# Prompt attention in 64-row and 64-column tiles, with feature-major value products

## The chip, the cores and the metric

The kernel runs on one core of one Trainium2 chip. The time is that of one execution on the device in microseconds (us), the median of three. A core has TensorE (PE, with its weight loads PEld), VectorE (DVE), ScalarE (ACT), GpSimd (POOL) and SyncE (SP, which issues DMAs). They run side by side and meet through semaphores. Matrix products leave TensorE into PSUM, eight banks of 512 float32 values in each of 128 partitions; all else lies in SBUF.

## The reference

One inference step of a decoder layer, for a prompt of 1024 rows and a group of eight sample sequences: half an FFN, a mixing part, half an FFN. The mixing part has two kinds of attention. The parts that are touched here belong to the prompt and are, cut short:

```
# differential attention: 4 heads, two components c of 64 features each, values of 128
s = einsum('bthcd,bshcd->bhcts', q, k) * HD**-0.5 - slopes * dist
p = masked_softmax(s, valid)
a = p[:, :, 0] - lam * p[:, :, 1]
o_diff = einsum('bhts,bshe->bthe', a, v)

# NSA: 8 query heads in 2 KV groups of 4, 64 features
#   c: 16 compressed blocks; s: selected blocks of 64 keys; w: a window of 512 keys
o_c = masked_softmax(q . ck  - slopes*dist_c) @ cv
o_s = masked_softmax(q . k_s - slopes*dist_s) @ v_s
o_w = masked_softmax(q . k_w - slopes*dist_w) @ v_w
o_nsa = g[..., 0:1] * o_c + g[..., 1:2] * o_s + g[..., 2:3] * o_w    # sigmoid gates
```

With 1024 prompt rows there are 16 blocks of 64 keys and all 16 are selected, so the selected branch is causal attention over all keys. `merge` then multiplies both outputs by up-projections, for which they must stand feature-major (features on partitions).

## The kernel before

One program in stages, each a block in which the five engines run lists of their own. The work of the prompt is cut into eight tiles of 128 rows (TILES = 8); tile i needs (i + 1) blocks of 128 keys.

`prompt_diff` runs four heads, two in each round of a hardware loop, eight tiles each: 16 beats and two more to drain. Each tile has two components. q lies in SBUF twice, once with rows 64 to 127 zeroed and once with rows 0 to 63 zeroed, so that a product over all 128 rows gives one component's scores. Component 0's scores go to PSUM banks 0 and 1, component 1's to banks 2 and 3. VectorE adds the bias and finds the negated maximum in one pass (L804), ScalarE takes the exponential and its sum (L841), VectorE combines the components: reciprocal (L814), component 0 times its 1/sum (L816), 1/sum times -lambda (L817), a fused multiply and add (L820). TensorE turns the result into banks 4 and 5 (L766), ScalarE copies it out (L848), TensorE multiplies it by the values into bank 6 or 7 (L774), ScalarE copies that (L853). The order of TensorE in beat u is: scores of component 0 of tile u, transposes of tile u-2, scores of component 1 of tile u, values of tile u-2. VectorE's is: reduction of component 0 of tile u, combine of tile u-1, reduction of component 1 of tile u.

`prompt_nsa` runs four query groups g, for each both KV heads j one after the other, eight tiles for each: 64 beats (`all_beats`). The selected branch plays the part of component 0 (banks 0 and 1) and window and compressed together that of component 1 (banks 2 and 3). q again is padded with zeros to 128 rows. TensorE turns the probabilities into banks 4 and 5, ScalarE copies the selected ones (L2005), VectorE the window ones (L1940, L1941). The value products are row-major: the turned probabilities are the stationary operand, all 128 columns of v the moving one (both KV heads' 64 columns, of which one half is used). VectorE multiplies the three branches by gate times 1/sum and adds them into o_n (L1951 to L1959). `turn_outputs` later turns o_n and od feature-major and splits each into a high and a low half for the next product (`hi` on ScalarE, `lo` on VectorE, L2092).

What sets the order is written out by hand: the loop over beats in each engine's list, and semaphores between the engines. The wait `pe.wait_ge(biased[c], ...)` in `scores` holds a component's two banks until VectorE has read them.

## Time and profile before

| | us |
|---|---|
| median of three runs | 4256.79 (4253.44 to 4258.2) |
| span of the profiled execution | 4247.0 |
| median less that span | 9.8 |
| prompt_diff, 2482.8 to 2636.0 | 153.2 |
| prompt_nsa, 2636.8 to 3041.2 | 404.4 |
| turn_outputs, 3041.6 to 3068.9 | 27.3 |

The span runs from the first to the last instruction. The profiled execution has no time of its own beside its span, so the 9.8 us are the difference to the median. The rest of the span belongs to the FFNs, the projection, the sample group's attention and the merge. Over the whole span TensorE is busy 85%, VectorE 35%, ScalarE 25%, GpSimd 9%, with a mean granted TensorE clock of 0.929 of 2.4 GHz. "Busy" of TensorE includes the modelled end of each matmul, so the start of the next one is the better mark of its pace.

### The profile page before, as it was taken

To read this page: it belongs to the slowest core of one execution; us is meant where nothing else is said; L and a number is where in the kernel's file an instruction comes from. 1 tells how busy PE (TensorE), PEld (TensorE's weight loads), DVE (VectorE), ACT (ScalarE), POOL (GpSimd) and SP (SyncE) were. 2 spreads that over 40 slices of the span, in tenths; PEclk is the share of its full clock that TensorE was granted. 3 is DMA by queue.
4 is the path that set the end of the run, shared out by engine and by line. 5 is a ranking of instruction groups with operands and counts; after the bars stand their busy time and mean duration, and the time that the engine had idled before them with its cause. 6 is when DMAs were issued, how large, how long until landed. Compare 5 with 4: busy or idle time off the path is not lost. (4 is left out here: it accounts for less than half of the span.)

```text
span 4247.0 us, 65977 instructions
## 1 busy us (share of the span) xinstructions
PE 3621.8 (85%) x24514; PEld 3322.3 (78%) x24514; DVE 1500.9 (35%) x3250; ACT 1081.8 (25%) x2124; POOL 374.9 (9%) x507
## 2 busy tenths in 40 slices
PE   4999999948999539968888877999788399999995
PEld 3999999938999539956665655777688299999994
DVE  5333333270111010024444445555631623232335
ACT  2212121121111010014433345444422321212122
POOL 1000000021000011013232300000000300000001
PEclk7999999978999869979998979999899699999997
DMA  2111111004433363248887711000053111111111
GB/s 78 40 49 40 49 40 46 28 0 133 121 92 92 138 209 119 89 159 312 303 303 287 283 56 40 6 6 6 20 157 114 30 40 41 44 44 44 40 44 42
DMA packets 293885, 401.78 MB, mean 95 GB/s; under 512 B 50197, under 2 KB 222614, under 8 KB 293638
## 3 DMA queue, kind: packets, MB, share of 16 engines
q1 hardware_dynamic: 255654, 309.55, 22.6%
q0 software_dynamic: 24368, 79.26, 5.3%
q10 hardware_dynamic: 13680, 10.72, 0.8%
q8 instruction: 93, 1.52, 0.1%
q14 instruction: 90, 0.74, 0.1%
HBM read 356.17 MB, written 47.27 MB: 95 GB/s over the span
## 5 line engine op out<-in xcount | busy, mean ns | idle before, releaser
L423 PE MATMUL ps<-f_hh,f_wh 128*128 128x364 f32 x2112 | 697.0, 330 | 81.7 <-DVE f_wl L368 81.7
L423 PE MATMUL ps<-f_hl,f_wh 128*128 128x364 f32 x2112 | 696.9, 330 | 0.0
L423 PE MATMUL ps<-f_hh,f_wl 128*128 128x364 f32 x2112 | 696.5, 330 | 0.0
L423 PEld LDWEIGHTS ps<-f_hh,f_wh 128*128 128x128 f32 x2112 | 398.4, 189 | 83.0 <-issue 83.0
L423 PEld LDWEIGHTS ps<-f_hl,f_wh 128*128 128x128 f32 x2112 | 399.0, 189 | 0.0
L423 PEld LDWEIGHTS ps<-f_hh,f_wl 128*128 128x128 f32 x2112 | 398.9, 189 | 0.0
L573 PE MATMUL ps<-pj_hh,pj_wh 128*128 128x364 f32 (+1 forms) x936 | 309.0, 330 | 52.3 <-DVE pj_wl L558 52.3
L443 PE MATMUL ps<-f_uh,f_wl 128*128 128x364 f32 x1056 | 348.6, 330 | 0.0
L443 PE MATMUL ps<-f_ul,f_wh 128*128 128x364 f32 x1056 | 346.6, 328 | 0.0
L443 PE MATMUL ps<-f_uh,f_wh 128*128 128x364 f32 x1056 | 345.9, 328 | 0.0
L368 DVE TENSOR_TENSOR f_wl<-f_raw,f_wh 128x1024 fp32r<-128x1024 f32 x132 | 157.2, 1220 | 506.0 <-ACT f_wh L342 484.6
L398 DVE TENSOR_TENSOR f_f<-ps,f_f 128x1092 f32<-128x1092 f32 x176 | 228.1, 1296 | 267.7 <-PE ps L443 267.7
L573 PE MATMUL ps<-pj_hl,pj_wh 128*128 128x364 f32 (+1 forms) x936 | 309.0, 330 | 0.0
L573 PE MATMUL ps<-pj_hh,pj_wl 128*128 128x364 f32 (+1 forms) x936 | 308.9, 330 | 0.0
L948 PE MATMUL ps<-pages,w 128*128 128x96 f32 x1536 | 257.0, 344 | 41.0 <-DMA cp_b<-cmp_b 41.0
L948 PEld LDWEIGHTS ps<-pages,w 128*128 128x128 f32 x1536 | 256.1, 209 | 41.3 <-issue 41.1
L342 ACT ACTIVATE f_wh<-f_raw 128x1024 fp32r<-128x1024 f32 x132 | 134.6, 1053 | 410.0 <-PE ps L443 408.8
L573 PEld LDWEIGHTS ps<-pj_hh,pj_wh 128*128 128x128 f32 (+1 forms) x936 | 174.8, 187 | 54.4 <-DVE pj_wl L558 52.9
L443 PEld LDWEIGHTS ps<-f_ul,f_wh 128*128 128x128 f32 x1056 | 199.1, 189 | 0.0
L443 PEld LDWEIGHTS ps<-f_uh,f_wl 128*128 128x128 f32 x1056 | 199.0, 188 | 0.0
L443 PEld LDWEIGHTS ps<-f_uh,f_wh 128*128 128x128 f32 x1056 | 198.4, 188 | 0.0
L558 DVE TENSOR_TENSOR pj_wl<-pj_raw,pj_wh 128x1024 fp32r<-128x1024 f32 x39 | 47.8, 1225 | 423.6 <-ACT pj_wh L536 423.6
(360 smaller groups left out, 5620.3 us busy)
## 6 DMA issues: line engine op xcount, KB each, us to landing
dpage<-cache_diff_kv SPq DMA_DIRECT2D x256, 512.0 KB, 7.4
f_raw<-ffn_w SPq DMA_DIRECT2D x132, 512.0 KB, 4.2
npage<-cache_nsa_kv POOLq DMA_DIRECT2D x256, 128.0 KB, 5.7
z_scratch<-pj_z POOLq DMA_DIRECT2D x38, 546.0 KB
pj_raw<-w_in SPq DMA_DIRECT2D x38, 512.0 KB, 4.2
pages<-cache_nsa_kv SPq DMA_DIRECT2D x96, 128.0 KB, 4.2
pages<-cache_nsa_kv POOLq DMA_DIRECT2D x80, 128.0 KB, 5.5
pages<-cache_nsa_kv ACTq DMA_DIRECT2D x80, 128.0 KB, 5.2
```

The costliest lines, as they stand in the source:

```text
L342: act.activation(wh[:, j % 3, :], raw[:, j % 3, :], ACT.Copy).then_inc(w_high, 1)
L368: dve.tensor_tensor(wl[:, j % 3, :], raw[:, j % 3, :], wh[:, j % 3, :].bitcast(F32), ALU.subtract).then_inc(w_split, 1)
L398: dve.tensor_tensor(acc, G.ps[:, s:s + NCH, 0:CH], acc, ALU.add).then_inc(down_added[o % 2], 1)
L423: last = pe.matmul(G.ps[:, s + c, 0:CH], w[a][:, j % 3, k * P:(k + 1) * P], h[b][:, k, c * CH:(c + 1) * CH], start=(k == 0 and n == 0), st ...
L443: last = pe.matmul(G.ps[:, s + c, 0:CH], w[a][:, (4 + m) % 3, o * P:(o + 1) * P], uu[b][:, m, c * CH:(c + 1) * CH], start=(m == 0 and n == ...
L558: dve.tensor_tensor(wl[:, j, :], raw[:, j, :], wh[:, j, :].bitcast(F32), ALU.subtract).then_inc(w_split[j], 1)
L573: last = pe.matmul(G.ps[0:cols, 3 * j + c, 0:CH], w[a][:, j, k * cols:(k + 1) * cols], h[b][:, k, c * CH:(c + 1) * CH], start=(k == 0 and ...
L948: mm = pe.matmul(G.ps[:, kind, 0:chunk * KVH], w1[:, kind, d, :], pages[:, c, :, kind, :, d], start=(d == 0), stop=(d == HD - 1))
```

## The change

In `prompt_diff` q is kept once, component 0 in rows 0 to 63 and component 1 in rows 64 to 127, and a score is made by two matmuls of 64 rows, one for each component, next to each other in the list. Both components' scores of a tile now wait for both reductions of the tile before. The hardware loop is written out: 32 beats and two more. VectorE does both reductions and then the combine; the multiplication by 1/sum of component 0 is gone from it, and ScalarE applies it when it copies the output.

In `prompt_nsa` one beat takes both KV heads, with the same pairs of 64 rows; selected and window scores share banks 0 to 3 one after the other. Transposes come in units of up to four blocks that alternate between banks 4 and 5; ScalarE copies the even units, VectorE the odd ones. The value products are feature-major: 64 columns of v are stationary, the turned probabilities move, and the two heads fill the two halves of the partitions. Gate times 1/sum is spread to 128 x 384 by VectorE, turned by TensorE (three transposes), and multiplied with the three products in one VectorE instruction; GpSimd adds the branches. After eight tiles ScalarE and VectorE write the high and low halves at once. The bias tables are made by GpSimd rather than ScalarE. `turn_outputs` keeps only od's half.

```diff
-        q, k, v = sb("q", [P, 2, 2, SEQ]), sb("k", [P, 2, SEQ]), sb("v", [P, 2, TILES, VD])
+        q, k, v = sb("q", [P, 2, SEQ]), sb("k", [P, 2, SEQ]), sb("v", [P, 2, TILES, VD])
...
+            def scores(u):
+                i, h = u % TILES, u // TILES
+                n = keys_of(u)
+                if i == 0:
+                    pe.wait_ge(q_scaled, h + 1)
+                wait(pe, biased[1], u)
                 for n0 in range(0, n, 512):
                     m = min(512, n - n0)
-                    last = pe.matmul(G.ps[:, 2 * c + n0 // 512, 0:m], q[:, j, c, i * P:(i + 1) * P], k[:, j, n0:n0 + m],
-                                     start=True, stop=True)
-                last.then_inc(s_ready[c], 1)
-
-            def turn(g, u):
-                pe.wait_ge(combined, g * U + u + 1)
-                pe.wait_ge(t_copied, g * U + u)
+                    for c in range(2):
+                        half = slice(c * HD, (c + 1) * HD)
+                        last = pe.matmul(G.ps[:, 2 * c + n0 // 512, 0:m], q[half, h % 2, i * P:(i + 1) * P], k[half, h % 2, n0:n0 + m],
+                                         start=True, stop=True)
+                last.then_inc(s_ready, 1)
...
+            for b in range(U + 2):
+                if b >= 2:
+                    turn(b - 2)
+                if b < U:
+                    scores(b)
+                if b >= 2:
+                    values(b - 2)
...
-                dve.tensor_scalar(p0, p0, inv[:, u % 4, 0:1], None, ALU.mult).then_inc(scaled, 1)
...
+                for c in range(2):
+                    dve.wait_ge(exped[c], u + 1)
+                dve.reciprocal(inv[:, s, :], total[:, s, :]).then_inc(inverted, 1)
+                dve.wait_ge(inverted, u + 1)
+                dve.scalar_tensor_tensor(ratio[:, s:s + 1], total[:, s, 0:1], inv[:, s, 1:2], G.nlam[:], ALU.mult, ALU.mult).then_inc(weighed, 1)
+                dve.wait_ge(weighed, u + 1)
+                dve.scalar_tensor_tensor(p0, p1, ratio[:, s:s + 1], p0, ALU.mult, ALU.add).then_inc(combined, 1)
+
+            for b in range(U + 1):
+                if b < U:
+                    negated_scores(b)
+                if b >= 1:
+                    combine(b - 1)
...
+                act.activation(G.od[:, i, h * VD:(h + 1) * VD], G.ps[:, 6 + u % 2, 0:VD], ACT.Copy, scale=inv[:, u % 4, 0:1]).then_inc(o_copied, 1)
...
+        def s_turns(u):
+
+            i = u % TILES
+            return [(j, t, min(4, i + 1 - t)) for j in range(2) for t in range(0, i + 1, 4)]
+
+        def w_turns(u):
+
+            slots = wide(u)[0] // P + 1
+            return [(j, t, min(4, slots - t)) for j in range(2) for t in range(0, slots, 4)]
+
+        def turns(u):
+            return len(s_turns(u)) + len(w_turns(u)) + 1
...
+            def tables(g):
+
+                wait(pool, w_biased, 2 * (g - 1) * TILES)
+                for j in range(2):
+                    slope = G.slopes[:, DIFF_H + j * GRP + g:DIFF_H + j * GRP + g + 1]
+                    for dst, src in ((bias_s, G.causal), (bias_w, G.causal_w), (bias_c, G.causal_c)):
+                        pool.tensor_scalar(dst[:, g % 2, j, :], src[:], slope, 1.0, ALU.mult, ALU.mult).then_inc(bias_made, 1)
...
+            def selected_scores(u):
+                g, i = u // TILES, u % TILES
+                n = keys_of(u)
+                if i == 0:
+                    pe.wait_ge(q_scaled, g + 1)
+                wait(pe, w_biased, 2 * u)
                 for n0 in range(0, n, 512):
                     m = min(512, n - n0)
-                    last = pe.matmul(G.ps[:, 2 * c + n0 // 512, 0:m], queries, k[:, c, first + n0:first + n0 + m], start=True, stop=True)
-                if c == 1:
-
-                    last = pe.matmul(G.ps[:, 3, P:P + NCB], queries, G.ckT[:, NB, :].rearrange("d (a c) -> d c a", c=2), start=True, stop=True)
-                last.then_inc(s_ready[c], 1)
-
-            def turn(g, u, c):
-                pe.wait_ge(exped[c], g * U + u + 1)
-
-                wait(pe, t_copied[1 - c], g * U + u + c)
-                count = (u % TILES + 1) if c == 0 else wide(u)[0] // P
-                src = (probs_s, probs_w)[c]
+                    for j in range(2):
+                        half = slice(j * HD, (j + 1) * HD)
+                        last = pe.matmul(G.ps[:, 2 * j + n0 // 512, 0:m], q[half, g % 2, i * P:(i + 1) * P], k[half, 0, n0:n0 + m],
+                                         start=True, stop=True)
+                last.then_inc(s_scored, 1)
...
+            def free_bank(n):
+                wait(pe, t_copied[n % 2], n // 2)
+
+            def turn_selected(u):
+                pe.wait_ge(s_exped, 2 * u + 2)
+                for x, (j, t0, count) in enumerate(s_turns(u)):
+                    n = s_turn(u, x)
+                    free_bank(n)
+                    for t in range(count):
+                        last = pe.transpose(G.ps[:, 4 + n % 2, t * P:(t + 1) * P], probs_s[:, u % RING_P, j, (t0 + t) * P:(t0 + t + 1) * P], G.ident[:])
+                    last.then_inc(t_ready[n % 2], 1)
...
+                for t in range(i + 1):
+                    for j in range(2):
+                        half = slice(j * HD, (j + 1) * HD)
+                        last = pe.matmul(G.ps[half, 6 + u % 2, P:2 * P], v[:, 0, t, half], sT[:, u % 2, j, t * P:(t + 1) * P], start=(t == 0), stop=(t == i))
...
+            for b in range(U + 2):
+                if b >= 2:
+                    turn_selected(b - 2)
+                if b < U:
+                    selected_scores(b)
+                if b >= 2:
+                    turn_window(b - 2)
+                    turn_weights(b - 2)
+                    selected_values(b - 2)
+                if b < U:
+                    window_scores(b)
+                if b >= 2:
+                    window_values(b - 2)
...
+            def shares(u):
+                g, i, s = u // TILES, u % TILES, u % 2
+                dve.wait_ge(w_exped, 2 * u + 2)
+                dve.wait_ge(s_exped, 2 * u + 2)
+                dve.reciprocal(inv[:, s, :, :], total[:, u % 4, :, :]).then_inc(inverted, 1)
+                dve.wait_ge(inverted, u + 1)
+                if u >= 2:
+                    n = weight_turn(u - 2)
+                    dve.wait_ge(t_ready[n % 2], n // 2 + 1)
+                gate = G.gates_t[:, i, :].rearrange("p (j g k o) -> p g k j o", j=KVH, g=GRP, o=1)[:, g, :, :, :]
+                dve.tensor_tensor(share[:, s, :, :].rearrange("p k (j d) -> p k j d", j=KVH),
+                                  inv[:, s, :, :].rearrange("p k (j o) -> p k j o", o=1).to_broadcast([P, 3, KVH, HD]),
+                                  gate.to_broadcast([P, 3, KVH, HD]), ALU.mult).then_inc(shared, 1)
+
+            def weigh(u):
+                n = weight_turn(u)
+                dve.wait_ge(w_valued, u + 1)
+                dve.wait_ge(t_copied[n % 2], n // 2 + 1)
+                dve.tensor_tensor(weight_rows[:, u % 2, :], G.ps[:, 6 + u % 2, 0:3 * P], weight_rows[:, u % 2, :], ALU.mult).then_inc(weighed, 1)
...
+            scale(0)
+            for b in range(U + 4):
+                if 2 <= b < U + 2:
+                    copy_selected(dve, 1, b - 2, copy)
+                if b < U:
+                    selected(b)
+                if 2 <= b < U + 2:
+                    copy_window(dve, 1, b - 2, copy)
+                if b < U:
+                    window_and_compressed(b)
+                if 1 <= b < U + 1:
+                    shares(b - 1)
+                if 3 <= b < U + 3:
+                    weigh(b - 3)
+                if b % TILES == TILES // 2 and b + TILES // 2 < U:
+                    scale(b // TILES + 1)
+                if b >= TILES + 3 and b % TILES == 3:
+                    low_of(b // TILES - 1)
...
+            for b in range(U + 4):
+                if 2 <= b < U + 2:
+                    copy_selected(act, 0, b - 2, copy)
+                if b < U:
+                    selected(b)
+                if 2 <= b < U + 2:
+                    copy_window(act, 0, b - 2, copy)
+                if b < U:
+                    window_and_compressed(b)
...
-            for n in range(4):
-                hi(n)
```

Three places in the order. First TensorE in prompt_diff, around the last tile (1024 keys) of a head; ps is PSUM, L758 scores, L766 transposes, L774 values. Before:

```order
L758 MATMUL ps<-pd_k,pd_q 128x512
L758 MATMUL ps<-pd_k,pd_q 128x384
L766 MATMUL ps<-ident,pd_probs 128x128 x5
L758 MATMUL ps<-pd_k,pd_q 128x512
L758 MATMUL ps<-pd_k,pd_q 128x384
L774 MATMUL ps<-pd_v,pd_aT 128x128 x5
L755 REGISTER_ALU
L758 MATMUL ps<-pd_k,pd_q 128x512 x2
L766 MATMUL ps<-ident,pd_probs 128x128 x6
L758 MATMUL ps<-pd_k,pd_q 128x512 x2
L774 MATMUL ps<-pd_v,pd_aT 128x128 x6
```

and after, where L766 and L774 are the same steps:

```order
L766 MATMUL ps<-ident,pd_probs 128x128 x5
L758 MATMUL ps<-pd_k,pd_q 128x512 x2
L758 MATMUL ps<-pd_k,pd_q 128x384 x2
L774 MATMUL ps<-pd_v,pd_aT 128x128 x5
L766 MATMUL ps<-ident,pd_probs 128x128 x6
L758 MATMUL ps<-pd_k,pd_q 128x512 x4
L774 MATMUL ps<-pd_v,pd_aT 128x128 x6
L766 MATMUL ps<-ident,pd_probs 128x128 x7
```

Component 0's scores of the last tile, which stood ahead of the six transposes, now stand with component 1's behind them.

Second, VectorE at the same tile; L804 (after: L799) is the reduction of one component. Before:

```order
L803 MEMSET pd_carrier 128x1
L804 ISA pd_probs,pd_nmax<-ps,pd_bias 128x1024
L804 ISA pd_nmax 128x1
L814 RECIPROCAL pd_inv<-pd_total 128x2
L816 TENSOR_SCALAR pd_probs<-pd_probs,pd_inv 128x896
L817 TENSOR_TENSOR pd_inv<-pd_inv,nlam 128x1
L820 SCALAR_TENSOR_TENSOR pd_probs<-pd_probs,pd_inv 128x896
L803 MEMSET pd_carrier 128x1
L804 ISA pd_probs,pd_nmax<-ps,pd_bias 128x1024
L804 ISA pd_nmax 128x1
```

and after:

```order
L798 MEMSET pd_carrier 128x1
L799 ISA pd_probs,pd_nmax<-ps,pd_bias 128x1024
L799 ISA pd_nmax 128x1
L798 MEMSET pd_carrier 128x1
L799 ISA pd_probs,pd_nmax<-ps,pd_bias 128x1024
L799 ISA pd_nmax 128x1
L809 RECIPROCAL pd_inv<-pd_total 128x2
L811 SCALAR_TENSOR_TENSOR pd_ratio<-pd_total,pd_inv,nlam 128x1
L813 SCALAR_TENSOR_TENSOR pd_probs<-pd_probs,pd_ratio 128x896
```

The combine moved behind the second reduction, and the multiplication L816 is gone.

Third, TensorE in prompt_nsa, one beat; before, L1863 and L1865 are transposes, L1850 and L1853 scores, L1875 to L1881 values, all of one KV head:

```order
L1863 MATMUL ps<-ident,pn_probs_s 128x128 x4
L1850 MATMUL ps<-pn_k,pn_q 128x512
L1850 MATMUL ps<-pn_k,pn_q 128x256
L1863 MATMUL ps<-ident,pn_probs_w 128x128 x4
L1865 MATMUL ps<-ident,pn_probs_w 64x128
L1875 MATMUL ps<-pn_v,pn_sT 128x128 x4
L1850 MATMUL ps<-pn_k,pn_q 128x512
L1850 MATMUL ps<-pn_k,pn_q 128x128
L1853 MATMUL ps<-ckT,pn_q 128x64
L1879 MATMUL ps<-pn_v,pn_wT 128x128 x4
L1881 MATMUL ps<-cv,pn_wT 128x128
```

and after, one beat of both heads, with the scores of the last tile (L1883 selected, L1896 and L1900 window and compressed), the transposes of a tile of six blocks (L1913, L1924, L1926, L1935 for the weights) and its values (L1950, L1959):

```order
L1913 MATMUL ps<-ident,pn_probs_s 128x128 x12
L1883 MATMUL ps<-pn_k,pn_q 128x512 x4
L1924 MATMUL ps<-ident,pn_probs_w 128x128 x5
L1926 MATMUL ps<-ident,pn_probs_w 64x128
L1924 MATMUL ps<-ident,pn_probs_w 128x128 x5
L1926 MATMUL ps<-ident,pn_probs_w 64x128
L1935 MATMUL ps<-ident,pn_share 128x128 x3
L1950 MATMUL ps<-pn_sT,pn_v 64x128 x12
L1896 MATMUL ps<-pn_k,pn_q 128x512 x2
L1896 MATMUL ps<-pn_k,pn_q 128x128 x2
L1900 MATMUL ps<-ckT,pn_q 128x64 x2
L1959 MATMUL ps<-pn_wT,pn_v 64x128 x10
```

The scores of the window moved behind the values of the selected branch, and a beat holds the work of both heads.

## Rows read from the trace of the kernel before

**Rows 1.** Stretches: us, busy PE, PEld, DVE, ACT, POOL, clock, DMA, GB/s.
```profile
2482.80:2636.00 153.20, 125.68 (x624) 87.83 (x624) 99.23 (x324) 80.96 (x196) 3.60 (x2) 0.91 0.15 41
2636.80:3041.20 404.40, 359.01 (x2288) 280.19 (x2288) 228.94 (x1040) 182.17 (x472) 1.81 (x1) 0.98 0.04 11
3041.60:3068.90 27.30, 11.62 (x66) 10.32 (x66) 26.65 (x25) 11.70 (x21) 0.25 (x4) 0.69 0.00 1
1800.00:1900.00 100.00, 58.77 (x406) 51.47 (x405) 19.40 (x86) 11.43 (x24) 13.71 (x26) 0.74 0.42 129
```

**Rows 2.** Timeline of TensorE, prompt stages: start, us, operation, count, idle before.
```profile
2492.04 4.58 PE L758 MATMUL ps<-pd_k,pd_q 128*128 128x128 f32 x10 [17.07 <-DVE pd_q L798]
...
2548.28 1.88 PE L758 MATMUL ps<-pd_k,pd_q 128*128 128x512 f32 x4
2550.00 0.82 PE L766 MATMUL ps<-ident,pd_probs 128*128 128x128 f32 x6
...
2648.31 1.19 PE L1850 MATMUL ps<-pn_k,pn_q 128*128 128x128 f32 x4 [12.98 <-DVE pn_q L1911]
...
2845.11 1.95 PE L1875 MATMUL ps<-pn_v,pn_sT 128*128 128x128 f32 x16
2846.90 0.60 PE L1850 MATMUL ps<-pn_k,pn_q 128*128 128x256 f32 x2
```

**Rows 3.** Timeline of TensorE in the sample group's attention.
```profile
2007.46 1.06 PE L1467 MATMUL ps<-dpage,sa_pdT 128*32 128x128 f32 x32
2008.45 0.66 PE L1474 MATMUL ps<-npage,sa_pnT 128*64 128x128 f32 x8
2009.04 0.65 PE L1404 MATMUL ps<-ident,sa_window 128*128 128x128 f32 x4
...
2013.68 1.93 PE L1467 MATMUL ps<-dpage,sa_pdT 128*32 128x128 f32 x32 [0.54 <-DVE sa_pnT L1620]
...
2027.76 1.07 PE L1421 MATMUL ps<-sa_kT,sa_qd 128*32 128x512 f32 x8
2028.64 0.61 PE L1428 MATMUL ps<-sa_kT,sa_qn 128*32 128x256 f32 x8
```

**Rows 4.** Groups, VectorE in prompt_diff: busy us, mean ns | idle before.
```profile
L804 DVE CUSTOM_DVE_ANT_0 pd_probs<-ps,pd_bias 128x1024 f32<-128x1024 f32 x8 | 9.8, 1220 | 3.4 <-issue 3.4
L814 DVE RECIPROCAL pd_inv<-pd_total 128x2 f32<-128x2 f32 x32 | 5.2, 162 | 3.8 <-ACT pd_probs L841 3.7
L820 DVE SCALAR_TENSOR_TENSOR pd_probs<-pd_probs,pd_inv 128x1024 f32<-128x1024 f32 x4 | 5.1, 1285 | 0.4
L804 DVE CUSTOM_DVE_ANT_0 pd_probs<-ps,pd_bias 128x128 f32<-128x128 f32 x8 | 2.3, 286 | 3.5 <-issue 3.2
L820 DVE SCALAR_TENSOR_TENSOR pd_probs<-pd_probs,pd_inv 128x128 f32<-128x128 f32 x4 | 1.4, 351 | 0.4
```

**Rows 5.** Groups of instructions in prompt_nsa.
```profile
L1906 DVE CUSTOM_DVE_ANT_0 pn_probs_w<-ps,pn_bias_w 128x640 f32<-128x640 f32 x32 | 26.2, 820 | 32.5 <-issue 32.5
L1997 ACT ACTIVATE pn_probs_w<-pn_probs_w,pn_least 128x64 f32<-128x64 f32 x64 | 21.3, 332 | 0.0
L1906 DVE CUSTOM_DVE_ANT_0 pn_probs_w<-ps,pn_bias_c 128x64 f32<-128x64 f32 x64 | 14.0, 220 | 0.0
L1997 ACT ACTIVATE pn_probs_s<-pn_probs_s,pn_least 128x1024 f32<-128x1024 f32 x8 | 9.2, 1148 | 18.6 <-DVE pn_least L1906 18.6
L2005 ACT ACTIVATE pn_sT<-ps 128x512 f32<-128x512 f32 x8 | 4.6, 574 | 0.0
L1825 POOL MEMSET pn_q<- 128x2048 f32 x1 | 1.8, 1809 | 150.3 <-POOLq L55 150.3
```

**Rows 6.** Timeline of VectorE in turn_outputs.
```profile
3060.55 2.48 DVE L2092 TENSOR_TENSOR onl<-ps,onh 128x512 fp32r<-128x512 f32 x4
```

**Rows 7.** Stretches, two neighbours in the sample group's attention.
```profile
2009.93:2013.34 3.41, 1.42 (x14) 0.80 (x14) 0.74 (x2) 1.97 (x7) 1.78 (x4) 1.00 0.88 257
2013.34:2016.75 3.41, 3.07 (x41) 2.26 (x42) 0.64 (x4) 0.64 (x3) 0.38 (x1) 0.50 1.00 360
```

More of the change, by code:

```diff
@@ L865 @@
+            table(0)
+            for b in range(U + 3):
+                if 2 <= b < U + 2:
+                    copy_t(b - 2)
+                if b < U:
+                    exps(b)
+                if b >= 3:
+                    copy_o(b - 3)
+                if b % TILES == 3 and b + TILES < U:
+                    table(b // TILES + 1)
 PAGE = 128
@@ L1815, in is_last, with wait, keys_of @@
-        def is_last(g):
-            return isinstance(g, int) and g == GRP - 1
+        def wait(eng, s, value):
+            if value > 0:
+                eng.wait_ge(s, value)
+        def keys_of(u):
+            return (u % TILES + 1) * P
         def wide(u):
@@ new lines, in _, with join @@
+        @block.gpsimd
+        def _(pool):
+            def tables(g):
[4 more added lines that the diff above has]
+                        pool.tensor_scalar(dst[:, g % 2, j, :], src[:], slope, 1.0, ALU.mult, ALU.mult).then_inc(bias_made, 1)
+            def join(u):
+                g, i = u // TILES, u % TILES
+                out = o_t[:, i * P:(i + 1) * P]
+                pool.wait_ge(weighed, u + 1)
+                if i == 0:
+                    wait(pool, low, g)
+                pool.tensor_tensor(out, weight_rows[:, u % 2, 0:P], weight_rows[:, u % 2, P:2 * P], ALU.add).then_inc(added, 1)
+                pool.wait_ge(added, u + 1)
+                pool.tensor_tensor(out, out, weight_rows[:, u % 2, 2 * P:3 * P], ALU.add).then_inc(summed, 1)
+            tables(0)
+            tables(1)
+            for u in range(U):
+                join(u)
+                if u % TILES == 0 and TILES <= u < U - TILES:
+                    tables(u // TILES + 1)
@@ new lines, in turn_weights, with all_copied @@
+            def turn_weights(u):
+                n = weight_turn(u)
+                free_bank(n)
+                pe.wait_ge(shared, u + 1)
+                for branch in range(3):
+                    last = pe.transpose(G.ps[:, 4 + n % 2, branch * P:(branch + 1) * P],
+                                        share[:, u % 2, branch, :], G.ident[:])
+                last.then_inc(t_ready[n % 2], 1)
+            def all_copied(n):
+                pe.wait_ge(t_copied[n % 2], n // 2 + 1)
+                wait(pe, t_copied[1 - n % 2], (n + 1) // 2)
@@ L1880, in values @@
                                   start=(t == 0), stop=(t == count - 1))
-                    pe.matmul(G.ps[:, 6 + u % 2, 0:P], wT[0:NCB, u % 2, count * P:(count + 1) * P], G.cv[:, NB, :],
-                              start=True, stop=True).then_inc(valued, 1)
+                for j in range(2):
+                    half = slice(j * HD, (j + 1) * HD)
+                    last = pe.matmul(G.ps[half, 6 + u % 2, 0:P], G.cv[0:NCB, NB, half], wT[0:NCB, u % 2, j, count * P:(count + 1) * P], start=True, stop=True)
@@ L1884, in _ @@
+                last.then_inc(w_valued, 1)
             pe.wait_ge(kv_in, 64)
[L1885 to L1897 removed]
@@ L1961, in _ @@
-            dve.wait_ge(q_cleared, 1)
-            scale(0, 0)
-            def beat(g, u):
-                now, two, three = back(g, u, 0), back(g, u, 2), back(g, u, 3)
-                if now:
-                    selected(*now)
-                if two:
-                    copy_t(*two)
-                if now:
-                    window_and_compressed(*now)
-                if three:
-                    combine(*three)
-                if u == TILES // 2:
-                    scale(g, 1)
-                if u == TILES + TILES // 2 and not is_last(g):
-                    scale(g + 1, 0)
@@ L2022, in _, with copy, exp, selected @@
-            all_beats(act, beat)
+            def copy(dst, src):
+                return act.activation(dst, src, ACT.Copy)
+            def exp(u, x, at, j):
+                return act.activation(x, x, ACT.Exp, bias=least[:, u % 4, at, j:j + 1], scale=-1.0, accum_out=total[:, u % 4, at, j:j + 1])
+            def selected(u):
+                wait(act, shared, u - 3)
+                for j in range(2):
+                    act.wait_ge(s_biased, 2 * u + j + 1)
+                    exp(u, probs_s[:, u % RING_P, j, 0:keys_of(u)], 1, j).then_inc(s_exped, 1)
```

489 lines of the change are left out of this document (209 added, 280 removed).

## The prediction, made before the changed kernel was run

> **What bounds the kernel now.** I read the stages first. The change touches three of them, one after the other, 585 us of the 4247.0 us span [rows 1]: prompt_diff 153 us, prompt_nsa 404 us, turn_outputs 27 us. Each row gives the length, then the busy time of TensorE, weight loads, VectorE, ScalarE and GpSimd, then the granted clock of TensorE. In prompt_nsa TensorE is busy 359 of 404 us at a clock of 0.98 of 2.4 GHz: it is the bound. In prompt_diff it is busy 82% at 0.91, in turns with VectorE. In turn_outputs VectorE fills 26.65 of 27.3 us.
>
> Next, TensorE's own time line [rows 2]. Four passes over 512 columns go from 2548.28 to 2550.00, so 0.43 us each; a score matmul has two passes, so 1024 columns of one component or head cost 1.72 us, 0.215 per block of 128. A transpose is one pass (six in 0.82 less the drain of 0.16, so 0.11 each); a value matmul two (16 passes from 2845.11 to 2846.90, 1.79, so 0.22 a block; its own 1.95 less these is the drain). In the largest tiles TensorE never stands still there: scores, transposes, scores, values follow each other. The order before lets it: component 0's scores stand ahead of the transposes that wait for VectorE.
>
> **prompt_diff.** The two score matmuls of a block become a pair of 64-row tiles. No row tiles side by side exist in the trace, but column tiles do [rows 3]: eight passes of 512 columns in four 32-column tiles take 0.88 us, the time of two passes, though they are issued one by one. I take the same for row tiles: both components for one's price, 36 blocks x 0.215 = 7.7 us a head where it was 15.5. The other end is no gain at all (rival two).
>
> What is given up is the overlap. TensorE's beat is now transposes of tile b-2, scores of b, values of b-2. The transposes wait for VectorE's combine of b-2, the last thing in VectorE's beat; VectorE's next reductions wait for the scores behind the transposes. So VectorE, transposes and scores run in series, and only the values (and ScalarE) lie beside VectorE. Per head of eight tiles [rows 4]: 16 reductions, linear in width from 0.286 to 1.220, so 16 x 0.753 = 12.05; 8 combines 0.351 to 1.285, 6.54; 16 small ones (reciprocal, ratio) at 0.162, 2.6; transposes 36 x 0.11 = 4.0; scores 7.7. Per beat add the drain 0.16, two changes of tile shape at about 0.1 (the 64-column group in rows 3 holds 0.59 for four paired passes of 0.11) and two hops of about 0.1 (the 0.4 idle over four combines): 0.55 x 8 = 4.4. That is 37.3 a head, 149 for four; with 9.2 to the first score [rows 1, 2] and about 4 behind the last (eight transposes 0.9, two copies of 0.57, values 1.8), 162 against 153.2: **+9**. The removed multiplication by 1/sum is out of the sum already; its scale rides on ScalarE's output copy, which has time. The halved q scaling (0.6 us, once ahead of the first head) and the dropped zeroing of q are worth under 1 us. Bounds of this term at full clock: -10, if the hops and half the combines find cover, and +40 without row tiles side by side.
>
> The Trainium skill, "TensorEngine Tiling (Array Packing)", section PSUM Bottleneck, says that tiling quickens TensorE but not the emptying of PSUM, which may then be the bound. By that alone VectorE's 21.2 a head would set prompt_diff at 98 us, 55 faster; the order of the instructions, which keeps TensorE in the same chain, goes against it.
>
> **prompt_nsa.** Per group of eight beats (both KV heads in a beat) TensorE's work before was scores 2 x (36 + 30) x 0.215 + 16 compressed at 0.22, transposes 148 x 0.11, values 148 x 0.22: 81 us, and with switches 97. After, pairs take half of scores (16) and values (16), with 24 transposes of the weights more: 51. But the beat again is a chain: selected scores, VectorE's reductions, ScalarE's exps, the copies that free the two transposing banks, weights, values, window scores, reductions, exps, and the copies of the next tile's transposes behind those exps on ScalarE. Per group [rows 2, 5]: selected scores 7.7; 16 selected reductions 12.05; the second exp 6.1 (0.28 + 0.109 per block: from 0.332 at 64 and 1.148 at 1024); a small copy of window columns 2.8 (0.35 each, an estimate for 256 columns from 0.574 for 512); last window transposes and weights 4.4; selected values 36 x 0.22 = 7.9; window scores 30 x 0.215 and compressed 1.8 = 8.2; the first window and compressed reduction 5.2 + 1.8 = 7.0 (0.820 at 640, 0.220 at 64); two exps of each, 11.0 + 5.3 = 16.3; a copy 0.574 x 8 = 4.6; selected transposes 72 x 0.11 = 7.9; hops and switches 0.8 x 8 = 6.4. Sum 91.4. In the four beats whose older tile has up to four blocks every unit has a free bank, and ScalarE's copy (2.3) drops out: 89.1. Four groups 356, first score at 11.5 [rows 1, 2], tail 4: 372 against 404.4, **-32**. Lower bound: TensorE alone, 4 x 51 + 15 = 219, which the waits exclude; I give the sum 25 us either way.
>
> Hidden at nothing: the bias tables on GpSimd, 4352 elements a group; at the 1.809 us for 2048 of the memset [rows 5] 3.8 us, at four times that 15, beside a group of 89. Only the first set is waited for, 11 us in (up to +4). The joins of two 128x128 a beat on GpSimd, the high halves on ScalarE and low halves on VectorE (one 128x1024 each a group) lie in the waits of their engines; the DMAs of q only grow fewer, and are due a group ahead.
>
> **turn_outputs** loses two batches of four low halves of 2.48 us on VectorE (one of two shown, [rows 6]). VectorE is full, so up to -5; the first batch stands where the square root is waited for anyway: **-3**.
>
> **The clock.** At 2.4 GHz all this makes +9 - 32 - 3 = -26. But TensorE will stand in long waits, and the trace shows what follows: after a stretch in which it was busy 1.42 of 3.41 us the next has a clock of 0.50 (1.2 GHz) [rows 7], and the 32 small passes that take 0.99 us at 2007.46 take 1.93 there [rows 3, 7]. Over stages, busy shares of 43, 59, 82 and 89% go with 0.69, 0.74, 0.91 and 0.98 [rows 1]. After the change TensorE has 21 us of work in 37.3 (57%) in prompt_diff and 51 in 89 (57%) in prompt_nsa; slowed, its share climbs to some 65%, between the second and third of these rows. In prompt_diff its waits are longest (two reductions and a combine, up to 4 us against 1.8 of values), so I take 0.75; in prompt_nsa they are cut up by transposes, so 0.85. TensorE's part of the chain is 13.3 a head (transposes, scores, switches), 53 in all: 53 x (1/0.75 - 1) = **+18**. In prompt_nsa it is 7.7 + 4.4 + 7.9 + 8.2 + 7.9 + 1.6 = 37.7 a group, 151: x (1/0.85 - 1) = **+27** (at 0.79, between those rows, +40; at 0.95, +8).
>
> **Sum:** prompt_diff +27, prompt_nsa -5, turn_outputs -3: +19. The profiled execution's span 4247.0 with the 9.8 us outside it is the 4256.8 of the median, so about **4275 us**, slower by 0.4%. Own range 4255 to 4300.
>
> **Rivals.**
> One, the clock holds: TensorE's waits, broken up by values and transposes, stay short enough that both stages keep above 0.95. For it: prompt_nsa has 0.98 now in spite of a hop in each beat; against it: 59% busy gave 0.74. Time 4247 - 26 + 9.8 = 4231, faster by 0.6%.
> Two, slower for another reason: the row tiles do not run together, since they share the array's columns (the column tiles of rows 3 don't). Scores then cost double: 31 in prompt_diff, 4 x 16 = 64 in prompt_nsa; TensorE is busier, at about 0.9, which costs its 300 us of the chain 33. 4231 + 95 + 33 = 4359. It decides as soon as a pair takes over 1.3 times one matmul.
> The Trainium skill, "TensorE: Matmul & The Clock Gate", Part 3, gives 3.07 times for four row tiles of 32 rows at 512 columns; no run here shows a pair of 64. By it a pair would be near one matmul's price.
> Three, in between: prompt_diff falls to 0.75 and prompt_nsa stays at 0.95. +27 - 24 - 3 = 0, 4257, no change.
>
> **Chances.** My forecast 0.46, rival one 0.30, two 0.08, three 0.16. A measurement tells 0.2% (8.5 us) from no change. Faster: rival one, and a little of three: 0.32. Same: most of three and a margin of the forecast: 0.16. Slower: the rest, 0.52. Range 4222 to 4325: it holds rival one with an error of 9 us, three, and the forecast with prompt_nsa's clock at 0.75; rival two is left out.
>
> **What would show it.** In the profile after: no idle VectorE or TensorE at once means overlap; I expect both below 70% in the two stages, TensorE's longest waits before the transposes, on the combine in prompt_diff and on exps and copies in prompt_nsa. A tile's two components of 1024 columns should end 1.8 us after they start (3.5 means rival two). prompt_diff 165 to 190 us, prompt_nsa 375 to 420, clocks 0.7 to 0.85; clocks above 0.95 make me wrong on the sign. turn_outputs 22 to 25 us.

## The result and the profile after

The changed kernel took 4300.97 us (median of four, 4294.0 to 4301.49), the kernel before 4257.49 (four, 4253.44 to 4265.47): 1.0101 times as long, 95% interval 1.0087 to 1.0114. That is 43 us slower. The forecast was slower, 4275 us; the time lies inside the stated range of 4222 to 4325 and just above the forecast's own, which ended at 4300, but the move is more than twice the 18 us foretold.

The three stages in the changed kernel, with the columns of [rows 1]:

```profile
2483.80:2669.90 186.10, 126.78 (x624) 83.69 (x624) 84.64 (x292) 84.98 (x196) 0.00 (x0) 0.79 0.11 34
2670.60:3091.40 420.80, 301.89 (x2384) 203.50 (x2384) 201.01 (x796) 173.37 (x504) 50.52 (x88) 0.84 0.04 11
3092.30:3116.40 24.10, 7.02 (x34) 6.07 (x34) 22.23 (x17) 7.35 (x13) 0.21 (x4) 0.57 0.00 0
```

prompt_diff went from 153.2 to 186.1 (+33), prompt_nsa from 404.4 to 420.8 (+16), turn_outputs from 27.3 to 24.1 (-3). TensorE, VectorE and ScalarE each have fewer busy microseconds over the three stages, and yet two stages are longer: what grew is waiting, and the clock fell to 0.79 and 0.84. In prompt_diff alone TensorE is busy as long as before (126.78 us against 125.68), with half the work in its scores: at the lower clock each product takes longer. (The span grew by 53 us and the medians by 43; the profiled execution of the kernel before was among its fastest, and identical stages differ by a few us between runs.)

In prompt_diff the longest waits of TensorE are the ones foretold, those of the transposes (L766) for the combine (L813). This view gives the engine, the waiting line and its releaser, the sum, the count and the longest:

```profile
PE ps L766 <- DVE pd_probs L813: 45.2, 25, 2.5
...
PE ps L774 <- ACT pd_aT L839: 5.0, 8, 1.1
```

One beat of it in time, the last tile of the second head (start, length, instruction, idle time before it):

```profile
2563.58 1.54 PE L766 MATMUL ps<-ident,pd_probs 128*128 128x128 f32 x6 [2.30 <-DVE pd_probs L813]
2565.06 2.91 PE L758 MATMUL ps<-pd_k,pd_q 64*128 64x512 f32 x8
...
2567.90 1.60 PE L774 MATMUL ps<-pd_v,pd_aT 128*128 128x128 f32 x12
2568.03 1.22 DVE L799 CUSTOM_DVE_ANT_0 pd_probs<-ps,pd_bias 128x1024 f32<-128x1024 f32 x1 [4.50 <-issue]
...
2570.77 1.15 DVE L813 SCALAR_TENSOR_TENSOR pd_probs<-pd_probs,pd_ratio 128x896 f32<-128x896 f32 x1
...
2571.98 0.99 PE L766 MATMUL ps<-ident,pd_probs 128*128 128x128 f32 x7 [2.48 <-DVE pd_probs L813]
```

VectorE stands still 4.50 us while TensorE turns and scores; then TensorE, after its values, stands still 2.48 us until the combine ends. Six transposes took 0.82 us with their drain at full clock [rows 2]; here, behind such a wait, they take 1.54, and the scores 2.84. The granted clock was 0.50 from the start of these transposes to the scores, 0.67 over the scores, and 1.00 again over the values: the slow stretch lies on the work that VectorE waits for.

In prompt_nsa one beat, the scores of the last tile of a group, reads as the chain that the prediction wrote down (lines between left out):

```profile
2852.64 1.99 PE L1883 MATMUL ps<-pn_k,pn_q 64*128 64x512 f32 x8
...
2854.82 1.23 DVE L2011 CUSTOM_DVE_ANT_0 pn_probs_s<-ps,pn_bias_s 128x1024 f32<-128x1024 f32 x1
...
2857.29 1.13 ACT L2092 ACTIVATE pn_probs_s<-pn_probs_s,pn_least 128x1024 f32<-128x1024 f32 x1
2857.86 0.66 PE L1924 MATMUL ps<-ident,pn_probs_w 128*128 128x128 f32 x4 [2.43 <-DVE pn_wT L2006]
2858.43 0.36 ACT L2089 ACTIVATE pn_wT<-ps 128x256 f32<-128x256 f32 x1
...
2859.37 0.55 PE L1935 MATMUL ps<-ident,pn_share 128*128 128x128 f32 x3
...
2859.85 1.53 PE L1950 MATMUL ps<-pn_sT,pn_v 128*64 128x128 f32 x24
...
2861.31 1.35 PE L1896 MATMUL ps<-pn_k,pn_q 64*128 64x512 f32 x8
...
2864.04 0.83 ACT L2092 ACTIVATE pn_probs_w<-pn_probs_w,pn_least 128x640 f32<-128x640 f32 x1 [4.28 <-DVE pn_least L2011]
...
2866.97 1.46 PE L1913 MATMUL ps<-ident,pn_probs_s 128*128 128x128 f32 x7 [1.62 <-ACT pn_sT L2089]
...
2868.36 0.80 PE L1883 MATMUL ps<-pn_k,pn_q 64*128 64x128 f32 x4
```

The window columns are turned and wait in PSUM for ScalarE's copy at 2858.43, which stands behind the selected exponential of 2857.29 in ScalarE's list; the window scores stand behind weights and selected values in TensorE's. VectorE's and TensorE's largest waits in the stage say the same (L1900 ends the window scores):

```profile
DVE pn_carrier L2010 <- PE ps L1900: 101.0, 29, 6.3
...
DVE pn_sT L2006 <- PE ps L1913: 24.9, 17, 4.6
```

```profile
PE ps L1924 <- DVE pn_wT L2006: 19.2, 12, 2.4
PE ps L1935 <- ACT pn_wT L2089: 18.6, 16, 2.4
PE ps L1924 <- ACT pn_wT L2089: 16.0, 11, 3.3
PE ps L1913 <- ACT pn_sT L2089: 14.6, 8, 2.1
```

### The profile page after: what moved, and what is told of

The parts are those of the page before. It is cut to its first block and busy times, and to the rows that moved or that the text cites. A ratio compares the mean times of both kernels' runs of the same rounds, so it can differ in the third digit from the quotient of the medians.

```text
span 4299.7 us, 65475 instructions
## 1 busy us (share of the span) xinstructions
PE 3563.5 (83%) x24578; PEld 3240.9 (75%) x24578; DVE 1453.3 (34%) x2966; ACT 1073.2 (25%) x2148; POOL 420.9 (10%) x592
```

## The experiments

Times are medians; the kernel before ran beside each group at 4257.32, 4257.09 and 4253.62 us. The stage rows have the columns of [rows 1].

**Scores first in prompt_diff.** Only TensorE's list changes:

```diff
             for b in range(U + 2):
-                if b >= 2:
-                    turn(b - 2)
                 if b < U:
                     scores(b)
                 if b >= 2:
+                    turn(b - 2)
                     values(b - 2)
```

> The changed kernel with one edit: in prompt_diff TensorE's beat is scores of b, transposes of b-2, values of b-2 (instead of transposes, scores, values). Theory (series: VectorE, transposes and scores follow one another): the scores, 10 to 12 us a head with drains and slow clock, go beside VectorE's combine, so prompt_diff falls from 187 us to 140 to 155 and the whole to about 4260. Rival (the 64-row pairs, their switches and drains are what is slow): the same instructions are there, so prompt_diff stays within 5 us of 187 and the whole at 4296 to 4301.

Measured: 4262.57 us, 1.0011 times the kernel before (0.9997 to 1.0025). The stage:

```profile
2485.30:2631.20 145.90, 107.48 (x624) 70.78 (x624) 84.75 (x292) 82.63 (x196) 0.00 (x0) 0.90 0.13 44
```

186.1 became 145.9, less than the 153.2 of before, with the same instructions. The transposes' waits for the combine went from 45.2 us to 0.7:

```profile
PE ps L774 <- ACT pd_aT L838: 24.1, 32, 1.1
...
PE ps L766 <- DVE pd_probs L812: 0.7, 1, 0.7
```

The series theory holds. TensorE now waits for ScalarE's copies (L774), but never over 1.1 us there, where it waited up to 2.5 us for the combine; the clock rose from 0.79 to 0.90, so part of the gain is the clock's.

**TensorE's waits filled in prompt_diff**, to take the clock apart from the order:

```diff
                     values(b - 2)
+                if 2 <= b < U:
+                    for _ in range((0, 0, 3, 5, 5, 5, 5, 5)[b % TILES]):
+                        pe.matmul(G.ps[:, 6 + b % 2, 2 * P:3 * P], G.ident[:], G.ident[:], start=True, stop=True)
```

> The changed kernel with up to five extra small products (identity by identity, 1.1 us in all at full clock, results unused) behind the values of each beat of prompt_diff from tile 2 on, where TensorE else waits for VectorE's combine. Theory (the clock, 0.79 there, costs some 19 of prompt_diff's 187 us): the clock rises above 0.93 and prompt_diff falls to 170 to 176, the whole to about 4287, although more work is done. Rival (the clock costs little, since slow stretches lie in waits): prompt_diff stays at 187 or gets longer by what sticks out of the waits, up to 10 us.

Measured: 4283.93 us, 1.0061 (1.0039 to 1.0084). The stage, and in it (TensorE's time line) the last tile of the second head, with the fill of L786:

```profile
2488.80:2654.70 165.90, 126.68 (x848) 92.23 (x848) 84.66 (x292) 84.97 (x196) 0.00 (x0) 0.95 0.12 39
```

```profile
2563.97 0.88 PE L766 MATMUL ps<-ident,pd_probs 128*128 128x128 f32 x6 [1.18 <-DVE pd_probs L816]
2564.78 1.99 PE L758 MATMUL ps<-pd_k,pd_q 64*128 64x512 f32 x8
2566.69 1.60 PE L774 MATMUL ps<-pd_v,pd_aT 128*128 128x128 f32 x12
2568.14 1.28 PE L786 MATMUL ps<-ident 128*128 128x128 f32 x10
```

More work, 20 us less (17 by the medians), more than the theory's 11 to 17: the lower clock took about that much of prompt_diff. At 0.95 the stage stands at 166, close to the 162 of the sum at full clock. Transposes and scores of this beat are faster (0.88 and 1.91 us with the drain against 1.54 and 2.84), the values behind them are not (1.60 in both): in this beat the clock had cost time in the chain, not beside it. The 1.91 us of the scores run from their start to the next instruction.

**The kernel before with the new order**, 128-row tiles kept:

```diff
                 for u in range(U + 2):
-                    if u < U:
-                        scores(g, u, 0)
                     if u >= 2:
                         turn(g, u - 2)
                     if u < U:
+                        scores(g, u, 0)
                         scores(g, u, 1)
...
                     if u < U:
                         negated_scores(g, u, 0)
+                        negated_scores(g, u, 1)
                     if u >= 1:
                         combine(g, u - 1)
-                    if u < U:
-                        negated_scores(g, u, 1)
```

> The kernel before with the order of the changed one in prompt_diff, tiles left at 128 rows: TensorE transposes of u-2, both components' scores of u, values of u-2; VectorE both reductions, then the combine. Theory (the order is what costs): VectorE 25.4 a head with its multiplication by 1/sum, transposes 4.0, scores 15.5, 0.45 x 8 of drains and hops, so 48.5 x 4 + 13 = 207, and with a lower clock up to 228, against 153; the whole 4310 to 4332. Rival (the 64-row form costs, not the order): prompt_diff within 10 us of 153, the whole at 4257 to 4267.

Measured: 4300.26 us, 1.0108 (1.0090 to 1.0126). The stage:

```profile
2478.40:2683.80 205.40, 138.38 (x624) 96.29 (x624) 100.80 (x324) 85.30 (x196) 3.60 (x2) 0.86 0.12 31
```

205.4 against 153.2: the order alone costs 52 us, just under the theory's 207 to 228. Against the changed kernel's 186.1 in the same order, the row tiles, the lighter combine and the written-out loop together are worth 19. So the tiles help, and the order that came with them took more away.

**ScalarE's copies first in prompt_nsa:**

```diff
                 if 2 <= b < U + 2:
                     copy_selected(act, 0, b - 2, copy)
+                    copy_window(act, 0, b - 2, copy)
                 if b < U:
                     selected(b)
-                if 2 <= b < U + 2:
-                    copy_window(act, 0, b - 2, copy)
-                if b < U:
                     window_and_compressed(b)
```

> The changed kernel with one edit in prompt_nsa: ScalarE copies the turned window columns and weights of b-2 ahead of the selected exponentials of b, not behind them. Theory (the two transposing banks wait for copies that stand behind exponentials in ScalarE's list: TensorE's waits on such copies sum to some 55 us): prompt_nsa falls from 418 us by 25 to 40, the whole to 4262 to 4276. Rival (the clock alone makes prompt_nsa longer, the order of copies is hidden): within 8 us of 418, the whole 4293 to 4301.

Measured: 4257.43 us, 1.0000 (0.9989 to 1.0011). The stage:

```profile
2661.90:3041.90 380.00, 284.90 (x2384) 193.40 (x2384) 201.03 (x796) 173.50 (x504) 50.65 (x88) 0.89 0.05 12
```

420.8 became 380.0: one exchange in ScalarE's list is worth 41 us, and the whole is level with the kernel before. (prompt_diff, unchanged here, took 179.7 us in this run where the changed kernel had 186.1.)

**Selected values behind the window values in prompt_nsa** (with two waits added, which keep PSUM's bank safe and are left out here):

```diff
                     turn_window(b - 2)
                     turn_weights(b - 2)
-                    selected_values(b - 2)
                 if b < U:
                     window_scores(b)
                 if b >= 2:
                     window_values(b - 2)
+                    selected_values(b - 2)
```

> The changed kernel with TensorE's beat of prompt_nsa reordered: the selected values go behind the window values, so that the window scores follow the turned weights at once. Theory (the stage is one chain through TensorE's list; VectorE waits 101 us for window scores): the selected values, some 8 to 10 us a group, leave the chain, and prompt_nsa falls from 418 us by 20 to 35, the whole to 4266 to 4281. Rival (VectorE's wait is only passed on to the copies of the transposing banks): less than 10 us.

Measured: 4287.15 us, 1.0068 (1.0050 to 1.0086). The stage, and VectorE's wait for the window scores in it:

```profile
2671.30:3078.40 407.10, 302.57 (x2384) 202.60 (x2384) 202.88 (x796) 175.06 (x504) 50.48 (x88) 0.84 0.04 11
```

```profile
DVE pn_carrier L2011 <- PE ps L1900: 63.9, 29, 4.8
DVE pn_sT L2007 <- PE ps L1913: 41.1, 34, 3.4
```

-14, between the theory's 20 to 35 and the rival's less than 10. The wait for the window scores fell by 37 us and the stage by 14, so more than half was passed on: VectorE's waits for the next transposes rose by 16, with the copies still behind the exponentials.

**TensorE's waits filled in prompt_nsa**, twice. First four small products behind the second selected unit and seven behind the second window unit:

```diff
+            def fill(u, count):
+                wait(pe, weighed, u - 1)
+                for _ in range(count):
+                    pe.matmul(G.ps[:, 6 + u % 2, 3 * P:4 * P], G.ident[:], G.ident[:], start=True, stop=True)
...
+                    if x == 1 and len(s_turns(u)) > 2:
+                        fill(u, 4)
...
+                    if x == 1 and len(w_turns(u)) > 2:
+                        fill(u, 7)
```

> The changed kernel with extra small products (identity by identity, results unused) in prompt_nsa where TensorE waits for a transposing bank: four behind the second selected unit (0.9 us), seven behind the second window unit (1.5 us), where a tile has more than two units. Theory (prompt_nsa's clock of 0.85 costs 27 to 32 of its 418 us): the clock rises above 0.93 and prompt_nsa falls to 388 to 398. The part of my sum that was too small at full clock, 372, shows as what is left above it. Rival (the clock is harmless here): 418 or more.

Measured: 4279.41 us, 1.0050 (1.0032 to 1.0068); the profiled execution took 4293.42. The stage:

```profile
2670.00:3085.10 415.10, 332.62 (x2792) 239.69 (x2792) 201.21 (x796) 173.32 (x504) 50.46 (x88) 0.88 0.04 11
```

TensorE waited 11.5 us in the fill's own wait for VectorE. The second try leaves that place out and fills behind the second window unit and ahead of the weights:

```diff
+                    if x == 1 and len(w_turns(u)) > 2:
+                        fill(u, 9)
...
                 n = weight_turn(u)
+                if len(w_turns(u)) > 2:
+                    fill(u, 4)
                 free_bank(n)
```

> As the first filled prompt_nsa, whose fills behind the selected transposes waited for VectorE themselves: now nine small products behind the second window unit (2.0 us) and four ahead of the turned weights (0.9 us), none behind the selected ones; tiles with more than two window units only. Theory (the clock of 0.85 costs 27 to 32 us): clock 0.92 or more and prompt_nsa 392 to 402 against 418. Rival (what the clock gives the fills take, or the chain is as long at full clock): 412 or more.

Measured: 4292.94 us, 1.0099 (1.0075 to 1.0122).

```profile
2664.40:3081.30 416.90, 336.84 (x2904) 249.53 (x2904) 201.09 (x796) 173.38 (x504) 50.58 (x88) 0.90 0.04 11
```

Both missed the theory's numbers: the clock rose from 0.84 to 0.88 and 0.90, and the stage gave 6 and 4 us. One beat of the second group, the one that scores the tile of six blocks, in the changed kernel and in the first filled run, and then the beat of the tile of four blocks in that run:

```profile
2818.43:2835.16 16.73, 11.60 (x81) 7.53 (x80) 9.15 (x30) 7.21 (x22) 2.19 (x4) 0.80 0.00 1
```

```profile
2818.18:2832.38 14.20, 11.54 (x102) 8.48 (x101) 9.16 (x30) 7.21 (x22) 2.18 (x4) 1.00 0.01 1
2794.24:2804.16 9.92, 9.24 (x49) 5.07 (x48) 4.93 (x24) 3.64 (x13) 0.91 (x2) 0.62 0.00 0
```

The beat of six blocks became 2.5 us shorter at a clock of 1.00, though it holds extra products. The beat of four blocks, which took 7.44 us at 1.00 in the changed kernel, became 2.5 us longer at 0.62. So the fill gave time in some beats and moved the low clock into others, and the stage gained little. The first run's median, 22 us below the changed kernel's, is more than its profiled stages show. What the clock takes of the whole of prompt_nsa stays open; that it costs one beat at least 2.5 us is shown.

**Score matmuls component by component in prompt_diff:**

```diff
-                for n0 in range(0, n, 512):
-                    m = min(512, n - n0)
-                    for c in range(2):
-                        half = slice(c * HD, (c + 1) * HD)
+                for c in range(2):
+                    half = slice(c * HD, (c + 1) * HD)
+                    for n0 in range(0, n, 512):
+                        m = min(512, n - n0)
```

> The changed kernel with the score matmuls of prompt_diff issued component by component instead of pair by pair (it differs only for tiles of over 512 keys, 4 to 7). Theory (the two row tiles run side by side only when neighbours in the list, and that is where the halved price comes from): of 5.6 us of scores a head in these tiles all but the last pass is no longer shared, so +4.5 a head, prompt_diff 15 to 22 us longer, the whole 4312 to 4325; a higher clock takes a few of these back. Rival (TensorE keeps both row tiles busy whatever the order, or never did): within 4 us.

Measured: 4300.07 us, 1.0111 (1.0090 to 1.0132), the stage 182.9. The last tile of the first head, at a clock of 1.00, to be held against 2564.78 to 2566.69 in the filled run, also at 1.00:

```profile
2520.93 1.99 PE L758 MATMUL ps<-pd_k,pd_q 64*128 64x512 f32 x8
2522.86 1.60 PE L774 MATMUL ps<-pd_v,pd_aT 128*128 128x128 f32 x12
```

1.93 us against 1.91: the theory that the two must be neighbours in the list falls. The two row groups run side by side in either order, here with two matmuls of each.

**All reorderings together**: the exchanges in ScalarE's and TensorE's lists of prompt_nsa shown above, and in prompt_diff the values one beat later still:

```diff
-            for b in range(U + 2):
-                if b >= 2:
-                    turn(b - 2)
+            for b in range(U + 3):
                 if b < U:
                     scores(b)
-                if b >= 2:
-                    values(b - 2)
+                if 2 <= b < U + 2:
+                    turn(b - 2)
+                if b >= 3:
+                    values(b - 3)
```

> All reorderings together, tiles and instructions as in the changed kernel: prompt_diff scores of b, transposes of b-2, values of b-3; prompt_nsa with ScalarE's window copies ahead of the exponentials and the selected values behind the window values. Theory (order, not the tiles, made the change slow): prompt_diff 130 to 150 us where the kernel before has 153 and the changed one 187; prompt_nsa 340 to 360 where they have 404 and 418; the whole 4165 to 4200, below the kernel before by 1.3 to 2.2%. Rival (the tiles' own cost or another engine bounds soon behind): not below 4235.

Measured: 4183.34 us, 0.9827 (0.9806 to 0.9848), its two stages:

```profile
2487.10:2619.30 132.20, 99.51 (x624) 70.36 (x624) 84.73 (x292) 83.41 (x196) 0.00 (x0) 0.89 0.15 49
2620.10:2978.80 358.70, 278.39 (x2384) 188.73 (x2384) 202.71 (x796) 174.87 (x504) 50.53 (x88) 0.90 0.05 13
```

**The same with the scores first in prompt_nsa too:**

```diff
+            for b in range(U + 3):
+                if b < U:
+                    selected_scores(b)
+                if 2 <= b < U + 2:
+                    turn_selected(b - 2)
+                if b >= 3:
+                    selected_values(b - 3)
+                if 2 <= b < U + 2:
+                    turn_window(b - 2)
+                if b < U:
+                    window_scores(b)
+                if 2 <= b < U + 2:
+                    turn_weights(b - 2)
+                    window_values(b - 2)
```

> As the run with all reorderings, but with TensorE's beat of prompt_nsa as selected scores of b, selected transposes of b-2, selected values of b-3, window transposes of b-2, window scores of b, weights and window values of b-2. Theory: the selected scores no longer wait behind transposes and the values of an older tile fill TensorE's waits, so the clock is higher than there; prompt_nsa 5 to 10 us shorter than with the other order. Rival (VectorE and ScalarE bound both orders): within 4 us of it.

Measured: 4161.56 us, 0.9771 (0.9756 to 0.9787), faster than either kernel.

```profile
2484.60:2617.00 132.40, 101.10 (x624) 70.81 (x624) 84.74 (x292) 83.37 (x196) 0.00 (x0) 0.88 0.15 48
2617.80:2954.10 336.30, 264.14 (x2384) 179.33 (x2384) 199.85 (x796) 173.08 (x504) 50.61 (x88) 0.95 0.05 14
```

prompt_nsa gained 22 us over the other order where 5 to 10 were expected, at a clock of 0.95. Of VectorE's 101.0 us of waiting for window scores 10.9 are left; its longest waits are now those for the turned selected columns:

```profile
DVE pn_sT L2008 <- PE ps L1913: 44.4, 45, 2.3
...
DVE pn_carrier L2012 <- PE ps L1900: 10.9, 14, 1.1
```

## Why the prediction was right or wrong

**The sign and the mechanism were right.** Both stages became chains through TensorE's list with the waits where they were put, and the clock fell to 0.79 and 0.84 (0.75 and 0.85 were taken). The rival that the clock holds is refuted; the one that row tiles do not run together as well (1.91 us for both components of 1024 keys, where one took 1.72 [rows 2] without the drain).

**prompt_diff: right.** +27 was forecast, +33 measured, and five runs with the same instructions in that stage span 179.7 to 189.9, the shortest at a clock of 0.83, the longest at 0.77. The parts: 162 at full clock (166 measured at 0.95, fill included), 18 for the clock (20 measured). The second part was helped by luck: the clock was taken as 0.75; at the 0.79 measured the same formula gives 14. One assumption inside was wrong in a small way: the values are not always beside VectorE. Here, in the changed kernel, the values of tile 6 outlast VectorE's short beat of tile 0, and the transposes follow them without idle time:

```profile
2573.97 3.35 PE L774 MATMUL ps<-pd_v,pd_aT 128*128 128x128 f32 x14 [0.58 <-ACT pd_aT L839]
...
2574.45 1.28 DVE L813 SCALAR_TENSOR_TENSOR pd_probs<-pd_probs,pd_ratio 128x1024 f32<-128x1024 f32 x1
...
2577.12 1.08 PE L766 MATMUL ps<-ident,pd_probs 128*128 128x128 f32 x8
```

The combine ended at 2575.73, the transposes began 1.4 us later.

The Trainium skill, "TensorEngine Tiling (Array Packing)", section PSUM Bottleneck, says that after a fourfold speedup of TensorE the copies out of PSUM may become the bottleneck. This stage isn't bound so: VectorE is busy 84.6 of 186.1 us, and 84.7 of 132.2 in the best order, and ScalarE 85.0 and 83.4, so neither is full.

**turn_outputs: right**, -3.2 against -3.

**prompt_nsa: the step that failed, by its size.** The sum gave 372 at full clock and 27 for the clock, 399; measured 420.8, so -5 became +16. This is most of what the forecast missed. The ends were right to 2 us (first scores after 13.1 us where 11.5 was taken; 4.4 behind the last products, 4 taken); the four groups took the other 403.3 us, 100.8 each where 89.1 + 6.7 were summed.

Where the 5.0 us a group come from shows in part in the second group, cut at each beat's first selected scores. Here are the three beats that score tiles of two to four blocks, then the three with five to seven:

```profile
2780.65:2804.01 23.36, 18.50 (x169) 11.97 (x168) 13.84 (x70) 11.25 (x39) 1.82 (x4) 1.00 0.01 2
2804.01:2852.64 48.63, 33.88 (x237) 22.46 (x238) 22.92 (x80) 20.54 (x56) 9.09 (x14) 0.79 0.00 1
```

The prediction's terms at full clock, hops included, come to 26.5 us for the first three and 38.5 for the others. So at a clock of 1.00 the sum was 3.1 too long, and at 0.79 the beats ran 10.1 over it. Two terms of the sum failed.

One is the price of the clock. For these last three beats it was 16 us of TensorE's chain at 0.85, so 2.8. But the beat of six blocks lost at least 2.5 us by itself, as the filled run shows, and the one of seven blocks 2.1 (in the first group 17.40 us at 0.80, in the second filled run 15.34 at 1.00). The formula spread a stage's mean clock evenly over TensorE's work, while the low clock lay on work right behind a wait, which is work of the chain (in prompt_diff's beat above 0.50 and 0.67 over transposes and scores, 1.00 over the values; in the six-block beat here the window scores, L1896, took 2.18 us, in the larger beat of the time line above 1.18). That it lay so in every beat was not measured.

The other is the end of the stage. The sum counts the start and the drain together as two ordinary beats, 17.5 us; they took 8.5 and 19.0, some 10 us more, once: half of what the four groups ran over.

"Hops and switches 0.8" a beat was short as well, but made up for: in the beat of the time line above, at a clock of 0.97, the terms that stand in series there are 1.72 + 2.44 + 1.15 + 0.35 + 0.55 + 1.32 + 1.30 + 1.04 + 2.32 + 0.57 + 0.77 = 13.5 (values and transposes of its own tiles), and 15.7 us passed: 2.2 for drains, changes of shape and hops. The sum put all fourteen transposes in series where seven lie beside VectorE, so it had 15.1 for the beat. How much of the remaining excess is the clock's and how much the chain's at full clock stays open.

**The base.** I took 9.8 us as lying outside the span. They don't: the changed kernel's profiled execution took 4301.23 us with a span of 4299.7. The profiled execution of the kernel before was simply faster than its median. This shifted no term.

**What decided the case** was treated in the prediction as given: the order in the lists. The tiles do take work from TensorE (in prompt_nsa it is busy 264.1 us in the best order, 359.0 in the kernel before); the scores lay in series with VectorE and ScalarE only because of where the calls stand. I named the order as the cause of the slowness, and the runs bear that out in both stages: 40 us by one exchange in prompt_diff, 41 by one in prompt_nsa, and 95 below the kernel before with all of them, no tile changed. No run separates what the row pairs, the feature-major values and the joining of the two heads are each worth in prompt_nsa.

## What to carry to other kernels

When matmuls get cheaper, walk one beat of each in-order list and ask what stands ahead of the instruction that the next engine waits for; put work that depends only on older tiles behind it. The two stages that became chains here paid twice, once in waits and once in the clock, and taking most of the waits out gave most of both back. To price the clock, look at the granted clock over the instructions of the chain, not over the stage. Copies that free a PSUM bank belong ahead of long work on the same engine, as the 41 us of ScalarE's exchange show.

## What the runs showed of the hardware

Two 64-row tiles run side by side at nearly the full rate of each: eight passes of 512 columns in 1.91 us with the drain, where four untiled passes took 1.72 without it, in whichever order their matmuls stand in the list (1.91 us neighbouring, 1.93 component by component, both at a clock of 1.00). Extra products whose results nobody reads made a stage 20 us shorter, by raising the clock from 0.79 to 0.95; in another stage they moved the low clock from some beats to others. And identical instructions in prompt_diff took from 179.7 us (clock 0.83) to 189.9 (0.77) between runs, while prompt_nsa repeated within 1 us (420.2 to 420.8).
